# Layer 0's windowed attention scores on 128 contraction rows; one modulation group moved, the other loaded tile by tile

### What is the reference?

```python
# modulation vectors of every layer, for tokens and for context
mod = silu_c @ ada_w[i] + ada_b[i]
mod_c = silu_cc @ ada_w[i] + ada_b[i]
sh_m, sc_m, g_m, sh_f, sc_f, g_f = jnp.split(mod[:, None, :], 6, axis=-1)
...
# layer 0: 16 query heads in 4 groups, head width 64, keys of 3 blocks of 128 and of the context
def softmax_with_sink(s, sink):
    m = jnp.maximum(jnp.max(s, -1, keepdims=True), sink)
    p = jnp.exp(s - m)
    return p / (jnp.sum(p, -1, keepdims=True) + jnp.exp(sink - m))
...
# after the output projection and after the experts
x = layer_norm(DN_ALPHA * x + g_m * y, ln_mix_g[i], ln_mix_b[i])
...
x = layer_norm(DN_ALPHA * x + g_f * y, ln_ffn_g[i], ln_ffn_b[i])
```

### What was edited?

Layer 0's scores. The f32 matmul of a key block is replaced by two rounded-f32 matmuls of 128 rows by 512 columns. The first multiplies the rounded keys, held twice (rows 0 to 63 and 64 to 127), by the rounded queries and by what the rounding left of them; the second multiplies what the rounding left of the keys by the rounded queries, with the row of ones and the row of maxima. GpSimd now copies each block of queries twice, ScalarE copies the keys a second time, and VectorE forms the rests of the keys (once for a group) and of the queries (`rest_q`, once a step, ahead of the step's first scores and maxima). The zeroing at the start moves from VectorE and ScalarE to GpSimd.

Modulation. Group 1 of layer 1 moves from the combining stage to layer 0's output projection, where its weights are asked for after the tables and its products stand after the last projection, ahead of the last two routing products. Group 2 stays in the combining stage, with its four pieces asked for at tiles 1 to 4.

```diff
--- before.py
+++ after.py
@@ -286,9 +286,12 @@
         self.w_in, self.zeroed, self.bias_in, self.used, self.summed, self.stored = (
             st.sem(n) for n in ("mod_in", "mod_zeroed", "mod_bias_in", "mod_used", "mod_summed", "mod_stored"))
 
+    def load_piece(self, eng, n):
+        load_mod_piece(self.io, eng, self.layer, self.quad * MOD_PIECES + n, self.w[n]).then_inc(self.w_in, 16)
+
     def load(self, eng):
         for n in range(MOD_PIECES):
-            load_mod_piece(self.io, eng, self.layer, self.quad * MOD_PIECES + n, self.w[n]).then_inc(self.w_in, 16)
+            self.load_piece(eng, n)
 
     def zero(self):
         self.nc.gpsimd.memset(self.bias[:, :], 0.0).then_inc(self.zeroed, 1)
...
-        k_round = [st.sb(f"k_round{b}", [P, TALL], F32R) for b in range(2)]
+        q_both = [st.sb(f"q_both{b}", [P, A_GROUP, P], F32R) for b in range(2)]
+        q_row = [st.sb(f"q_row{b}", [P, A_GROUP, P], F32R) for b in range(2)]
+        k_twice = [st.sb(f"k_twice{b}", [P, TALL], F32R) for b in range(2)]
+        k_lo = [st.sb(f"k_lo{b}", [P, TALL], F32R) for b in range(2)]
         ident_h, mask_h = st.sb("ident_h", [P, P], BF16), st.sb("mask_h", [P, 2 * P], BF16)
         zeros = st.sb("zeros", [P, TALL])
         sinks, sink_raw = st.sb("sinks", [P, A_HEADS]), st.sb("sink_raw", [P, A_HEADS])
         probs = [st.sb(f"probs{b}", [P, 5, HQ]) for b in range(2)]
         outs = [st.sb(f"outs{b}", [P, A_GROUP, A_HD]) for b in range(2)]
-        raw, top, denom, inv = (st.sb(n, [P, A_GROUP]) for n in ("raw", "top", "denom", "inv"))
...
@@ -765,31 +771,38 @@
 
             @block.gpsimd
             def _(pool):
-                pool.wait_ge(k_zeroed, 2)
-                for b in range(2):
-                    nc.gpsimd.memset(k[b][A_HD:VW, :], 1.0).then_inc(ones_ready, 1)
-                    pool.wait_ge(ones_ready, b + 1)
+                for b in range(2):
+                    nc.gpsimd.memset(k_lo[b][A_HD:P, :].bitcast(F32), 0.0).then_inc(zeros_ready, 1)
+                    nc.gpsimd.memset(q_row[b][A_HD:P, :, :].bitcast(F32), 0.0).then_inc(zeros_ready, 1)
+                pool.wait_ge(zeros_ready, 4)
+                for b in range(2):
+                    nc.gpsimd.memset(k_lo[b][A_HD:VW, :].bitcast(F32), 1.0).then_inc(ones_ready, 1)
                 with pool.Fori(0, TURNS) as i:
                     for b in range(2):
                         pool.wait_ge(k_in[b], 16 * i + 16)
                         pool.wait_ge(scored, i * STEPS * A_GROUP + 2 * A_GROUP)
                         st.settle(pool)
-                        nc.gpsimd.tensor_copy(k_round[b][0:A_HD, :], k[b][0:A_HD, :]).then_inc(k_rounded, 1)
+                        if b == 1:
+                            pool.wait_ge(key_scored, i * CHUNKS + AHEAD)
+                            st.settle(pool)
+                        nc.gpsimd.tensor_copy(k_twice[b][0:A_HD, :], k[b][0:A_HD, :]).then_inc(k_rounded, 1)
                         for s, (b_s, blk) in enumerate(PAIR):
                             if b_s == b:
                                 if blk in (0, FIRST):
                                     pool.wait_ge((q_first_in if blk == 0 else q_in)[b], 16 * i + 16)
                                 pool.wait_ge(scored, (i * STEPS + s + 1) * A_GROUP)
                                 st.settle(pool)
-                                nc.gpsimd.tensor_copy(q_round[s % 2][0:A_HD, :, :], q[b][0:A_HD, :, blk * P:(blk + 1) * P]).then_inc(q_rounded, 1)
+                                pool.wait_ge(key_scored, i * CHUNKS + AHEAD + (before[s - 1] if s else -len(keys_of(STEPS - 1))))
+                                st.settle(pool)
+                                nc.gpsimd.tensor_copy(q_both[s % 2][0:A_HD, :, :], q[b][0:A_HD, :, blk * P:(blk + 1) * P]).then_inc(q_rounded, 1)
+                                nc.gpsimd.tensor_copy(q_row[s % 2][0:A_HD, :, :], q[b][0:A_HD, :, blk * P:(blk + 1) * P]).then_inc(q_row_ready, 1)
 
             @block.tensor
             def _(pe):
                 pe.sem_inc(scored, 2 * A_GROUP)
                 pe.sem_inc(pv_full, 2)
+                pe.sem_inc(key_scored, AHEAD)
                 pe.wait_ge(ones_ready, 2)
-                pe.wait_ge(zeros_ready, 4)
-                pe.wait_ge(q_zeroed, 2 * A_GROUP)
                 pe.wait_ge(const_ready, 2)
                 with pe.Fori(0, TURNS) as i:
 
...
-                        qb, a = q_round[s % 2][:, h, :], ps_a[h % 2]
+                        qb, kb, a = q_both[s % 2][:, h, :], k_twice[b], ps_a[h % 2]
                         if tiles:
-                            nc.tensor.matmul(a[:, at:BANK], qb, k_round[b][:, tiles[0] * P:(tiles[-1] + 1) * P], start=True, stop=False)
+                            nc.tensor.matmul(a[:, at:BANK], qb, kb[:, tiles[0] * P:(tiles[-1] + 1) * P], start=True, stop=False)
                             masked = [(t, m) for t, m in ((blk - 1, 0), (blk + 1, 1)) if t in tiles]
                             for t, m in masked:
                                 c = at + (t - tiles[0]) * P
                                 nc.tensor.matmul(a[:, c:c + P], ident_h[:, :], mask_h[:, m * P:(m + 1) * P],
                                                  start=False, stop=(t, m) == masked[-1])
-                        nc.tensor.matmul(a[:, BANK:BANK + CTX], qb, k_round[b][:, SEQ:TALL], start=True, stop=True).then_inc(scored, 1)
...
@@ -827,13 +840,14 @@
                         t = keys_of(s)[c]
                         n = before[s] + c
                         if c == 0:
-                            if blk in (0, FIRST):
-                                pe.wait_ge((q_first_in if blk == 0 else q_in)[b], 16 * i + 16)
+                            pe.wait_ge(q_row_ready, i * STEPS + s + 1)
                             pe.wait_ge(row_ready, i * STEPS + s + 2)
+                            pe.wait_ge(k_split, 2 * i + b + 1)
                         pe.wait_ge(exp_done, i * CHUNKS + n + 1)
                         mask = {blk - 1: 1, blk + 1: 0}.get(t) if t < NT_X and blk < NT_X else None
-                        last = nc.tensor.matmul(ps_b[n % 2][:, :], k[b][:, t * P:(t + 1) * P], q[b][:, :, blk * P:(blk + 1) * P],
-                                                start=True, stop=mask is None)
+                        nc.tensor.matmul(ps_b[n % 2][:, :], k_twice[b][:, t * P:(t + 1) * P], q_both[s % 2][:, :, :], start=True, stop=False)
+                        last = nc.tensor.matmul(ps_b[n % 2][:, :], k_lo[b][:, t * P:(t + 1) * P], q_row[s % 2][:, :, :],
+                                                start=False, stop=mask is None)
                         if mask is not None:
                             last = nc.tensor.matmul(ps_b[n % 2][:, :].rearrange("p (h q) -> p h q", h=A_GROUP), ident_h[:, :],
...
                 nc.scalar.activation(mask_h[:, :], const("mask"), ACT.Copy).then_inc(const_ready, 1)
-                act.wait_ge(zeros_full, 1)
-                for b in range(2):
-                    for h in range(A_GROUP):
-                        nc.scalar.activation(q[b][A_HD:P, h, :], zeros[A_HD:P, :], ACT.Copy).then_inc(q_zeroed, 1)
                 with act.Fori(0, TURNS) as i:
 
                     def sink_part(s):
                         act.wait_ge(diff_ready, i * STEPS + s + 1)
                         nc.scalar.activation(sink_exp[s % 4][:, :], diff[s % 4][:, :], ACT.Exp, scale=A_SCALE).then_inc(sink_exp_done, 1)
 
+                    def double_k(b):
+                        act.wait_ge(k_rounded, 2 * i + b + 1)
+                        nc.scalar.activation(k_twice[b][A_HD:P, :], k[b][0:A_HD, :], ACT.Copy).then_inc(k_doubled, 1)
+
+                    double_k(0)
                     sink_part(0)
                     for s in range(STEPS):
+                        if s == STEPS // 2 - 2:
+                            double_k(1)
                         act.wait_ge(pv_full, i * STEPS + s + 1)
                         for c in range(len(keys_of(s))):
                             n = before[s] + c
-                            act.wait_ge(key_scored, i * CHUNKS + n + 1)
+                            act.wait_ge(key_scored, i * CHUNKS + n + 1 + AHEAD)
                             nc.scalar.activation(probs[s % 2][:, c, :], ps_b[n % 2][:, :], ACT.Exp, scale=A_SCALE).then_inc(exp_done, 1)
                         if s + 1 < STEPS:
                             sink_part(s + 1)
...
@@ -937,9 +949,9 @@
                         dve.wait_ge(max_ready, A_GROUP * (i * STEPS + s + 1) + 2)
                         nc.vector.tensor_tensor(top[:, :], raw[:, :], sink_g, ALU.max).then_inc(top_ready, 1)
                         dve.wait_ge(top_ready, i * STEPS + s + 1)
-                        nc.vector.tensor_tensor(diff[s % 4][:, :], sink_g, top[:, :], ALU.subtract).then_inc(diff_ready, 1)
+                        nc.vector.tensor_tensor(diff[s % 4][:, :], sink_g, top[:, :].bitcast(F32), ALU.subtract).then_inc(diff_ready, 1)
```

(119 more changed lines are left out.)

5 lines of the change are left out of this document (removed).

### What did one profiled run look like?

The page is one execution under the profiler, slowest core; times in us unless marked ns, Lnnn a source line. Parts: engine busy times, 40 slices in busy tenths (PEclk is TensorE's granted clock), DMA queues, the critical chain, the costliest instruction groups (busy, mean ns, idle before and its releaser), DMA issues. The chain is left out here.

```text
span 3688.6 us, 38249 instructions
## 1 busy us (share of the span) xinstructions
PE 3117.0 (85%) x13922; PEld 1532.9 (42%) x13922; DVE 1165.7 (32%) x1754; ACT 785.2 (21%) x1353; POOL 695.7 (19%) x538
## 2 busy tenths in 40 slices
PE   3797999978669999995188799999979579999990
PEld 1586666644323333331044444444434333333330
DVE  1322444423330000002721456666633420000007
ACT  1212222211101111111223344444431111111112
POOL 0010000012200000001400255555552100000004
PEclk7898999989779999997599899999999789999995
DMA  7222231252278999875611000000014189999945
GB/s 318 83 71 58 95 110 69 82 203 102 115 312 340 385 383 419 342 296 219 258 67 23 8 12 12 15 12 12 11 53 159 60 353 384 379 393 368 379 172 199
DMA packets 180442, 676.15 MB, mean 183 GB/s; under 512 B 40913, under 2 KB 67793, under 8 KB 157617
## 3 DMA queue, kind: packets, MB, share of 16 engines
q1 hardware_dynamic: 147376, 588.86, 41.3%
q10 hardware_dynamic: 19792, 47.27, 3.4%
q0 software_dynamic: 13104, 37.76, 2.9%
HBM read 582.76 MB, written 101.02 MB: 185 GB/s over the span
## 5 line engine op out<-in xcount | busy, mean ns | idle before, releaser
L2188 PE MATMUL moe_ps_g<-moe_wgu,moe_xT 128*64 128x512 f32 x2240 | 508.1, 595 | 4.3 <-DMA moe_wgu<-in_moe_w_up 4.3
L1312 POOL TENSOR_TENSOR mla_acc<-mla_acc,mla_probs 128x512 f32<-128x512 f32 x256 | 345.0, 1362 | 116.4 <-ACT mla_probs L1502 116.1
L2322 DVE COPY moe_aT<-moe_ps_a 128x256 f32<-128x256 f32 x108 | 45.8, 424 | 746.4 <-PE moe_ps_a L2198 746.4
L2188 PE MATMUL moe_ps_g<-first_wgu,moe_xT 128*64 128x512 f32 x1216 | 278.8, 601 | 2.2 <-ACT moe_xT L2266 2.2
L2188 PEld LDWEIGHTS moe_ps_g<-moe_wgu,moe_xT 128*64 128x64 f32 x2240 | 155.2, 137 | 294.4 <-issue 292.3
L2152 POOL DMA_INDIRECT first_rows<-scratch_h,ff_tokens x55 | 54.7, 994 | 1155.2 <-PE moe_ps_x L2175 1033.9
L1502 ACT ACTIVATE mla_probs<-mla_ps_b 128x512 f32<-128x512 f32 x320 | 190.9, 596 | 343.5 <-PE mla_ps_b L1397 334.7
L2211 PE MATMUL moe_ps_y<-moe_wd,moe_aT 128*64 128x512 f32 x1120 | 254.3, 596 | 0.5 <-DVE moe_aT L2322 0.5
L1561 DVE TENSOR_REDUCE mla_top<-mla_ps_a 128x1 f32<-128x1280 f32 x128 | 190.4, 1487 | 97.5 <-PE mla_ps_a L1371 97.1
L2272 ACT ACTIVATE moe_silu<-moe_ps_g 128x256 f32<-128x256 f32 x108 | 41.5, 384 | 738.7 <-PE moe_ps_g L2188 738.7
L835 PE MATMUL wat_ps_b<-wat_q,wat_k 128*128 128x512 f32 x336 | 178.0, 623 | 5.3 <-DVE wat_q L942 5.2
(11 more groups left out here) (289 smaller groups left out, 4383.4 us busy)
## 6 DMA issues: line engine op xcount, KB each, us to landing
moe_wgu<-in_moe_w_gate SPq DMA_DIRECT2D x45, 2048.0 KB, 12.4
moe_wgu<-in_moe_w_up SPq DMA_DIRECT2D x45, 2048.0 KB, 17.4
moe_wd<-in_moe_w_down SPq DMA_DIRECT2D x45, 2048.0 KB, 11.8
first_wgu<-in_moe_w_gate SPq DMA_DIRECT2D x19, 2048.0 KB, 13.5
first_wgu<-in_moe_w_up SPq DMA_DIRECT2D x19, 2048.0 KB, 18.4
first_wd<-in_moe_w_down SPq DMA_DIRECT2D x19, 2048.0 KB, 14.6
scratch_y<-moe_y ACTq DMA_DIRECT2D x216, 128.0 KB, 7.7
mods_w<-in_ada_w SPq DMA_DIRECT2D x8, 2048.0 KB, 23.2
```

Of the source, the lines that this page charges most:

```text
L1312: nc.gpsimd.tensor_tensor(sum_at[:, :], sum_at[:, :], probs[:, here, j, :], ALU.add).then_inc(added[j], 1)
L2188: last = nc.tensor.matmul(ps_g[n % 2][s * UNIT:(s + 1) * UNIT, :], xT[m % 2][:, k, at:at + UNIT], wgu[b][:, :, k, s * HALF:(s + 1) * HALF] ...
```

### How fast was the old version?

| quantity | value |
|---|---|
| median of 3 runs | 3695.74 us (3694.51 to 3696.12) |
| profiled execution, its own time | 3690.43 us |
| span of its profile | 3688.6 us |
| TensorE busy | 3117.0 us (85%) |
| VectorE busy | 1165.7 us (32%) |
| ScalarE busy | 785.2 us (21%) |
| GpSimd busy | 695.7 us (19%) |
| mean granted TensorE clock | 0.915 of full speed |

### What was expected?

TensorE was taken to set the pace in layer 0's attention. Attention minus 15 us, combining stage minus 16 and output projection plus 13 summed to minus 18: 3678 us, range 3650 to 3700.

### What happened to the run time?

New time over old: 1.0032, so close to no change.

| | before | after |
|---|---|---|
| median | 3695.93 us (3693.25 to 3702.02, 8 runs) | 3708.94 us (3702.89 to 3717.49, 8 runs) |
| ratio after / before | | 1.0032, 95% interval 1.0022 to 1.0041 |
| span of the profile | 3688.6 us | 3701.5 us |

The change makes the kernel slower by 0.32%, about 12 us, where 18 us less were forecast; the time lies outside the stated range.

The account below looks back on a forecast made before the run.

Parts of the forecast that it names:

- The cost of a key block: Layer 0's attention: 0.91 us now, 0.46 us as two rounded matmuls, removing about 76 us of TensorE time over 168 key blocks.
- the sum: Attention: 76 us removed, 55 given back, keys' subtractions plus 5, shorter start minus 4; about 20 gained, 15 after the clock.
- The wait for the subtraction: Attention: TensorE idles 1.3 to 1.5 us in nearly each of 40 steps behind VectorE's new query subtraction, 55 us given back.
- the lower clock: Attention: a lower granted clock takes some of the gain of about 20 us, leaving 15.
- the subtractions for the keys: Attention: VectorE's new subtractions for the keys add 5 us.
- The rival: Attention, from the light-step filling run: clock falls with lighter matmuls or other idling, spells stay, 3709 to 3715 us; no chance given.
- The output projection: Layer 0's projection: plus 13 us, 5 for a delayed copy, 3 for sum and store, 5 for 8 MB of queued weights.
- The combining stage: Without 10 MB of weights ahead of VectorE's first operands: 9 us there, 7 from later transfer waits, minus 16.
- The way to end slower: TensorE gaps reach 2 us, clock falls, attention loses 15 us, weights' queue holds projection by 20: 3705 us; slower 0.11.

### Why was the prediction wrong?

**The main cause.** The gain of the cheaper score matmuls was consumed inside attention by the place of one VectorE operation. VectorE subtracts the rounded queries after finishing an earlier step, and TensorE waits for it 35 times in 40 steps (44.4 us in all). The steps around the end of each group of heads are light: the last two blocks, with two key blocks each instead of up to five, and the first block of the next group. There the work between two waits is smallest, and at the end of the first and of the third group the granted clock falls to 1.2 GHz for 27.3 us across them. With that subtraction placed one step earlier, and everything else of the change kept, the kernel took 3649.9 us (ratio to before 0.9866), against 3708.9 us (1.0032) for the change as made. Attention's part alone gives 1.0025 (1.0016 to 1.0035), the modulation's part alone 1.0001 (0.9992 to 1.0010), so the loss comes with attention's part. The measured 13 us are the rest of larger terms of both signs, though, and other edits cancel them too: with attention as changed, asking for the moved modulation weights later in the projection brought the kernel to 0.9999.

**The cost of a key block: right in kind, its gain 12 us too large.** The prediction took 0.91 us for the f32 matmul and 0.46 us for the two rounded ones, from rounded matmuls that follow each other at 0.23 us. In the trace they do so only within a row of them; the first behind another kind of matmul takes 0.31 us, so that most pairs take 0.54. Without the wait a full-window step of five key blocks fell from 11.53 to 9.62 us, 1.9 us against 2.25 forecast, which is 0.38 us a key block. For the 168 key blocks that makes 64 us instead of the 76 of the sum (an estimate from these steps). The Trainium skill, page "TensorE: Matmul & The Clock Gate", section "Back-to-back issue gap", gives 216 ns for the distance of two single matmuls of 512 columns at 2.4 GHz, and about 131 ns for a sustained stream; the trace, with 0.23 us, is near the first and shows nothing of the second.

**The wait for the subtraction: right, a little smaller.** 1.3 to 1.5 us a step, 55 us in all, were forecast from VectorE's order of work. Measured were 44.4 us, 6.1 of them at the loop's second turn and some 1.1 in each of the other 34 waits; full-window steps took about 1.3 us longer with the subtraction in its place than without (10.9 to 9.62). The two misses, 12 us of gain and 11 us of waits, cancel by luck. Over the 29 steps that are neither light nor at a turn the change gained 19.8 us (317.7 to 297.9), about the 20 forecast for the whole stage.

**The step that failed: the lower clock, taken at 5 us.** The prediction spread the average over all 40 steps and took 5 us for a lower clock. The six light steps at the end of the first and of the third group went from 44.3 to 68.2 us, 24 us more. Four of them have only two key blocks to save on and the full wait to pay. More than that, TensorE, which was busy 10.0 of 10 us there before, was busy 7.9, and the next 27.3 us ran at 1.2 GHz. In the whole attention behind its start 72 us ran at 1.2 GHz, 10 before. Filling only the waits in light steps with matmuls that nobody reads, with VectorE's work unchanged, held 2.4 GHz at the end of the first group and brought its three light steps from 34.1 to 24.9 us: of the 11.9 us that they had lost, 9.1 are the clock's and 2.8 the wait's. It brought the whole kernel to 0.9988 of the time before. An estimate for the stage: from 401.0 us, less 64 for the cheaper matmuls and plus 44.4 for the waits, to the measured 409.4 there are 28 us left for the lower clock and the subtractions for the keys, which the sum had at 5 each. The fall comes behind waits of 1.05 to 1.40 us. The rival, that the lighter matmuls bring the clock down by themselves, is refuted for the end of the first group; it isn't for the rest, since with the subtraction earlier the clock of the stage was 0.94 against 0.97 before. Of the 31 us at 1.2 GHz that are left there, 24 lie around the loop's second turn, where TensorE still waits 6.0 us, and no run separates the two. The Trainium skill, page "TensorE: Matmul & The Clock Gate", section "A second HAM failure mode: psum-queue depth-cycling", describes this kind: an engine that idles briefly and often between groups of matmuls switches between its two clock levels. The trace agrees, with 1.00 in one window and 0.50 in the next.

**The output projection: tail right, queue and clock under-sized.** 13 us were forecast and 18.5 measured. From the last projection to the routing stage 8.0 us were added, as the prediction had it: 5 for a copy of ScalarE that stands behind the moved products (4.7 measured) and 3 for the sum and store that follow (3.3). Up to the last projection it was 10.5 us against the 5 forecast for 8 MB of weights queued ahead of the third tile's operand: a wait of 6.4 us for that operand and time at 1.2 GHz. Asking for the weights after the last operands took 5.3 us off the stretch (216.9 to 211.6), and 10.6 us off the median of the kernel. The rest of both stays open.

**The combining stage: nearly right.** 9 us sooner at VectorE's first operation were forecast, 9.0 measured; 7 from later waits on transfers, 5.5 measured (108.6 to 103.1 us).

**The way to end slower.** The prediction named gaps that reach 2 us and bring the clock down with them, so that attention loses 15 us, and a projection held by 20 us through the weights' queue, at 3705 us. The first is what happened in kind, but the gaps needed no 2 us: 1.05 to 1.40 us, somewhat less than was forecast for the likeliest case, were enough in the light steps, and attention was 8.4 us longer. The queue held the projection by 6.4 us and not by 20. That 3705 is near the measured 3708.9 is in part luck: 15 and 20 less the 16 of the combining stage make 3715. The mechanism was seen and its condition was not priced.

### What carries over to other kernels?

Where an engine sets the pace and its work is made shorter, look at what its next operation waits for in the other engines' program order: an operation moved ahead of work that nobody waits for (here one line, 59 us) can be worth more than the saving itself. Price a stage by its kinds of steps and not by its average step: the lightest steps have the least to save and the same wait to pay. A wait of TensorE costs its own time and, where it makes the engine's work thin, the time of what follows at 1.2 GHz; the windows with the granted clock show which it is.

### What did the runs show of the hardware?

- TensorE at 7.88 us busy in a stretch of 10 was followed by 27.3 us at 1.2 GHz, without any wait over 1.4 us in that stretch; at 9.3 to 10.0 us of 10 in the kernel before, the clock stayed.
- Matmuls that do nothing useful made the kernel 16 us faster than without them (0.9988 against 1.0032 of the time before).
- Kernels whose attention is the same code had their spells at 1.2 GHz at other places: the profile of the changed kernel has 72 us of them in attention (409.4 us from row to row), the one with attention's part alone two spells more (420.0 us). A single profile can show a good or a bad case. The executions of the kernels with these gaps spread over 14.6 us (8 runs) and 26.5 us (10 runs, weights later), those with the subtraction earlier over 5.3 us (4 runs); as the kernel before spreads over 12.6 us (27 runs), the gaps aren't shown to be the reason.
